# Mixer probabilities turned by diagonal matrices that GpSimd forms, and head outputs produced already turned

### What is the reference?

```python
def masked_probs(s, mask, sink=None):
    ...
    e = jnp.exp(s - m)
    denom = jnp.sum(e, axis=-1, keepdims=True)
    if sink is not None:
        denom = denom + jnp.exp(sink - m)
    return e / jnp.where(denom > 0, denom, 1.0)
...
    for l in range(DEPTH_2):
        h = rmsnorm(x, norm_mix[l])
        ...
        o_a = swa_mixer(...)   # 8 heads of 64, window 128, sinks
        o_b = nsa_mixer(...)   # 8 heads of 64: g0*compressed + g1*selected + g2*windowed
        o_c = mla_mixer(...)   # 8 heads, 96 wide for scores, 64 wide for values
        g = jax.nn.sigmoid(g_br.astype(jnp.float32)).reshape(B, S, N_BRANCH, D).astype(x.dtype)
        merged = (g[:, :, 0] * (o_a @ w_br_a[l])
                  + g[:, :, 1] * (o_b @ w_br_b[l])
                  + g[:, :, 2] * (o_c @ w_br_c[l]))
        x = x + merged @ w_out[l]
        ...
```

### Which lines change?

Each of the 16 steps other than `cmp` now turns its probabilities by a plain matmul against a diagonal matrix that holds 1/sum (times the gate) of every query, one diagonal for each of four heads, in place of the transpose. VectorE works the factors out one step ahead, and GpSimd multiplies them into the identity (`diag`, one buffer, 128 x 512). For `cmp` VectorE multiplies the probabilities by the factor before the turn. The output matmuls change sides: the values (128 x 64) are stationary, the turned probabilities (128 columns) move, and the result lands turned, even heads in lanes 0 to 63 and odd heads in lanes 64 to 127. VectorE copies or adds it unscaled. The turning of `o_a`, `o_b`, `o_c` after the steps is dropped; ScalarE and VectorE split the turned outputs directly.

```diff
-                        turn_probs("layer", step, l)
+                        tag, kbs = step_tag(step), keys_of(step) // P
+                        p4 = PT.ap[:, :].rearrange("p (i b n) -> p i b n", i=4, b=2)
+                        pe.wait_ge(probs.sem, probs.at("layer", tag, l))
+                        pe.wait_ge(diag_ready, len(WEIGHED) * l + WEIGHED.index(step) + 1)
+                        claim(PT, tag, l)
+                        for i in range(4):
+                            for b in range(kbs):
+                                ins = pe.matmul(p4[:, i, b, :], scores[:, n % 2, i, b * P:(b + 1) * P], diag[:, i, :], start=True, stop=True)
+                        ins.then_inc(PT.full, 1)
                         return
-                    pe.wait_ge(probs.sem, probs.at("layer", step_tag(step), l))
+                    pe.wait_ge(blocks_scaled, len(CMP_STEPS) * l + CMP_STEPS.index(step) + 1)
...
+                def turned_output(step, v):
+
+                    tag, kbs = step_tag(step), keys_of(step) // P
+                    claim(O, tag, l)
+                    pe.wait_ge(PT.free, PT.nth("layer", tag, l))
+                    for c in range(2):
+                        for b in range(kbs):
+                            for half in range(2):
+                                ins = pe.matmul(O.ap[half * HD:(half + 1) * HD, c * P:(c + 1) * P], v(2 * c + half, b), probs_t[:, 2 * c + half, b, :],
+                                                start=b == 0, stop=b == kbs - 1)
+                    ins.then_inc(O.full, 1)
...
-                        pe.matmul(O.ap[:, :], probs_t[:, 0, 0, :], cmp_v[:, :, :].rearrange("p h d -> p (h d)"), start=True, stop=True)\
-                            .then_inc(O.full, 1)
+                        v = cmp_v[:, :, :].rearrange("p h d -> p (h d)")
+                        for c in range(KF):
+                            ins = pe.matmul(O.ap[:, c * P:(c + 1) * P], v[:, c * P:(c + 1) * P], probs_t[:, 0, 0, :], start=True, stop=True)
+                        ins.then_inc(O.full, 1)
...
-                for name, src in (("a", o_a), ("b", o_b), ("c", o_c)):
-                    ...
-                    turn_rows(f"o{name}", [lambda tb, k=k, s=src: s[:, tb, k * P:(k + 1) * P] for k in range(KF)], l)
...
-                for name in "ab":
-                    turned("layer", f"o{name}", 2, l)
+                for i, name in enumerate("ab"):
+                    pe.wait_ge(heads_low_ready, 6 * l + 2 * i + 2)
                     product_wide("layer", f"br{name}", (o_high[name], o_low[name]), l)
...
+                    if name == "mem":
+                        for n, step in enumerate(MIXER_STEPS):
+                            if step[0] != "cmp":
+                                pool.wait_ge(inverse_ready, len(WEIGHED) * l + WEIGHED.index(step) + 1)
+                                if step != WEIGHED[0]:
+                                    before = WEIGHED[WEIGHED.index(step) - 1]
+                                    pool.wait_ge(PT.full, PT.nth("layer", step_tag(before), l))
+                                pool.tensor_tensor(diag, ident[:, :].unsqueeze(1).broadcast_to([P, 4, P]),
+                                                   rden[:, n % 2, 0:4].unsqueeze(2).broadcast_to([P, 4, P]), ALU.mult).then_inc(diag_ready, 1)
...
                 for name in "abc":
-                    turned_high(f"o{name}", KF, o_high[name], l)
+                    last = {"a": SWA_STEPS, "b": WIN_STEPS, "c": MLA_STEPS}[name][-1]
+                    act.wait_ge(O.free, O.nth("layer", step_tag(last), l))
+                    for r in range(2):
+                        act.activation(o_high[name][:, 2 * r:2 * r + 2, :], heads_t[name][:, 2 * r:2 * r + 2, :], ACT.Copy).then_inc(x_high.sem, 1)
...
+                    if step[0] == "win":
+                        dve.tensor_tensor(out_t, out_t, sums, ALU.add).then_inc(O.free, 1)
                     else:
-                        finish_step("layer", step, o_c[:, step[2], step[1] * SEQ:(step[1] + 1) * SEQ].rearrange("p (i d) -> p i d", d=HD), l)
+                        dve.tensor_copy(out_t, sums).then_inc(O.free, 1)

                 mixer_mask(0)
                 mixer_mask(1)
+                mixer_inverse(0)
                 for n, step in enumerate(MIXER_STEPS):
-                    if step[0] == "cmp":
-                        total_blocks(n, step)
+                    if n + 1 < len(MIXER_STEPS):
+                        mixer_inverse(n + 1)
                     if n + 2 < len(MIXER_STEPS):
                         mixer_mask(n + 2)
                     mixer_finish(n)
```

More of the change, by code:

```diff
@@ L284, in down_order @@
     return [(half, tb) for tb in range(TB) for half in range(2)]
-LAYER_USES = {"G0": 34, "G1": 33, "S": 29, "P": 30, "O": 45, "X": 30}
+LAYER_USES = {"G0": 34, "G1": 33, "S": 29, "P": 30, "O": 42, "X": 27}
 def two_blocks(nc, t, out):
@@ L459, in two_blocks @@
         cmp_blk = arena[:, at + 2112:at + 3136].rearrange("p (v j n) -> p v j n", v=2, j=16)
-        cmp_tmp = arena[:, at + 3136:at + 3136 + HALF].rearrange("p (h d) -> p h d", d=HD)
-        o_a, o_b, o_c = (view(at + 1024 * i, TB, HALF) for i in range(3))
+        diag = arena[:, at + 3136:at + 3136 + HALF].rearrange("p (i n) -> p i n", n=P)
+        o_a = view(at, TB, HALF)
+        heads_t = {name: view(at + 1024 * i, KF, SEQ) for i, name in enumerate("abc")}
         lat_t = view(at + 1024, 5, SEQ)
@@ L480, in two_blocks @@
         at = S_AT + 3072
-        o_tmp = view(at, 4, HD)
-        at += 256
         mla_v = rot[:, 0, 0:1024].rearrange("p (t n) -> p t n", t=TB)
@@ L621, in two_blocks @@
         rows = Named(sem("rows_ready"), first=(1, ["h_left", "h_right", "gy0", "gy1", "mg0", "mg1", "h2_0", "h2_1"]),
-                     layer=(LAYERS, ["swa", "nsa", "twice", "lat", "mk", "blk", "hcv", "mla_v", "ob", "mem", "merged"]))
+                     layer=(LAYERS, ["swa", "nsa", "twice", "lat", "mk", "blk", "hcv", "mla_v", "mem", "merged"]))
         masked = Named(sem("scores_masked"), first=(1, [step_tag(s) for s in FOX_STEPS]), layer=(LAYERS, [step_tag(s) for s in LAYER_STEPS]))
@@ L627, in two_blocks @@
         g_col_ready, last_used = sem("g_col_ready"), sem("last_used")
+        inverse_ready, blocks_scaled, heads_low_ready = sem("inverse_ready"), sem("blocks_scaled"), sem("heads_low_ready")
+        diag_ready = sem("diag_ready")
+        WEIGHED = [step for step in MIXER_STEPS if step[0] != "cmp"]
         bg_tanhed, cmp_tanhed = sem("bg_tanhed"), sem("cmp_tanhed")
@@ L1321, in mixer_output @@
                         pe.wait_ge(PT.free, PT.nth("layer", step_tag(step), l))
-                        pe.matmul(O.ap[:, :], probs_t[:, 0, 0, :], cmp_v[:, :, :].rearrange("p h d -> p (h d)"), start=True, stop=True)\
-                            .then_inc(O.full, 1)
+                        v = cmp_v[:, :, :].rearrange("p h d -> p (h d)")
+                        for c in range(KF):
+                            ins = pe.matmul(O.ap[:, c * P:(c + 1) * P], v[:, c * P:(c + 1) * P], probs_t[:, 0, 0, :], start=True, stop=True)
+                        ins.then_inc(O.full, 1)
                     elif step[0] == "mla":
-                        output_step("layer", step, lambda s, i, b: mla_v[:, b, (4 * s[1] + i) * HD:(4 * s[1] + i + 1) * HD], l)
+                        turned_output(step, lambda i, b: mla_v[:, b, (4 * step[1] + i) * HD:(4 * step[1] + i + 1) * HD])
                     else:
                         at_v = {"swa": C_AV, "sel": C_VS, "win": C_VW}[step[0]]
-                        output_step("layer", step, lambda s, i, b: proj[:, b, at_v + HD * (i // 2):at_v + HD * (i // 2 + 1)], l)
+                        turned_output(step, lambda i, b: proj[:, b, at_v + HD * (i // 2):at_v + HD * (i // 2 + 1)])
                 mixer_scores(0)
@@ L1397, in _ @@
                 mem_half(0)
-                turned("layer", "oc", 2, l)
+                pe.wait_ge(heads_low_ready, 6 * l + 6)
                 w = split_chunk("brc", KF, D, l)
@@ L3161, in total_blocks, with block_of, mixer_inverse @@
                     st.settle()
+                    dve.tensor_tensor(block_scores(n), block_scores(n), over(rden[:, n % 2, :], CMP), ALU.mult).then_inc(blocks_scaled, 1)
+                def block_of(step, chunks):
+                    return heads_t["b" if step[0] in ("sel", "cmp", "win") else "a" if step[0] == "swa" else "c"][:, chunks, step[2] * P:(step[2] + 1) * P]
                 def finish_blocks(n, step):
-                    tag, o = step_tag(step), o_b[:, step[2], :].rearrange("p (h d) -> p h d", d=HD)
+                    tag, o = step_tag(step), block_of(step, slice(0, KF))
+                    dve.wait_ge(O.free, O.nth("layer", step_tag(MIXER_STEPS[n - 1]), l))
                     dve.wait_ge(O.full, O.nth("layer", tag, l))
-                    dve.tensor_tensor(cmp_tmp, O.ap[:, :].rearrange("p (h d) -> p h d", d=HD), over(rden[:, n % 2, :], HD), ALU.mult).then_inc(O.free, 1)
```

(42 more changed lines are left out.)

### What did one profiled run look like?

How to read it: one execution, slowest core, us unless ns; L and a number is a source line. 1 busy time by engine, 2 the same in 40 slices (tenths; PEclk the granted TensorE clock), 3 DMA queues, 4 the chain that set the end, 5 groups by cost and what they waited for, 6 DMA issues and landing times.

```text
span 1673.5 us, 22371 instructions
## 1 busy us (share of the span) xinstructions
PE 1590.7 (95%) x9359; PEld 1237.3 (74%) x9359; DVE 939.6 (56%) x1374; ACT 654.3 (39%) x960; POOL 27.1 (2%) x89
## 2 busy tenths in 40 slices
PE   5999999989999899999999999999999999999998
PEld 1998655454545377687888899978768878889986
DVE  3876676642222465556675566545466567556653
ACT  2543411111111243556545544335265744543441
POOL 1000010100000000000000000000000000000000
PEclk9999999999999999999999999999999999999999
DMA  9555519979999943333345355545424235435551
GB/s 309 189 186 201 202 52 332 386 289 414 411 423 381 353 142 129 102 137 109 133 152 180 123 192 172 191 154 192 154 76 152 101 130 191 157 130 185 202 181 71
DMA packets 153155, 333.33 MB, mean 199 GB/s; under 512 B 17764, under 2 KB 69222, under 8 KB 140774
## 3 DMA queue, kind: packets, MB, share of 16 engines
q1 hardware_dynamic: 147504, 326.94, 53.9%
q10 hardware_dynamic: 5558, 5.06, 0.9%
HBM read 330.94 MB, written 1.05 MB: 198 GB/s over the span
## 4 chain that ended last, share of the span: by engine, by line
PE 81%; DVE 9%; DMA 4%; ACT 4%; issue 1%; POOL 0%; ACTq 0%; POOLq 0%; DVEq 0%; SPq 0%
PE ps_g L737 19%; PE ps_g L718 15%; PE ps_g L1142 6%; PE ps_g L1282 6%; PE ps_s L1538 4%; PE ps_p L1538 3%; PE ps_o L785 3%; PE ps_g L878 3%; DVE ring_r L2314 2%; PE ps_p L718 2%; PE ps_o L1171 2%; DMA ring<-in_w_mod_dram 1%; PE ps_x L1171 1%; PE ps_p L775 1%; DMA arena<-in_w_up_dram 1%
## 5 line engine op out<-in xcount | busy, mean ns | idle before, releaser
L2314 DVE TENSOR_TENSOR ring_r<-ring,late_w 128x4096 fp32r<-128x4096 f32 (+1 forms) x50 | 216.9, 4339 | 153.3 <-ACT late_w L1876 153.3
L1876 ACT ACTIVATE late_w<-ring 128x4096 fp32r<-128x4096 f32 (+1 forms) x50 | 178.2, 3563 | 126.7 <-PE ps_p L1538 42.8
L737 PE MATMUL ps_g<-hf_high,ring_r 128*128 128x256 f32 x640 | 179.0, 280 | 0.0
L737 PE MATMUL ps_g<-hf_high,late_w 128*128 128x256 f32 x576 | 162.1, 281 | 0.0
L737 PE MATMUL ps_g<-h_t_r,late_w 128*128 128x256 f32 x576 | 161.3, 280 | 0.0
L737 PEld LDWEIGHTS ps_g<-hf_high,ring_r 128*128 128x128 f32 x640 | 122.0, 191 | 0.0
L737 PEld LDWEIGHTS ps_g<-h_t_r,late_w 128*128 128x128 f32 x576 | 108.6, 189 | 0.0
L737 PEld LDWEIGHTS ps_g<-hf_high,late_w 128*128 128x128 f32 x576 | 108.1, 188 | 0.0
L1900 ACT ACTIVATE arena<-arena,neg_max 128x256 f32<-128x256 f32 (+1 forms) x160 | 71.5, 450 | 40.9 <-DVE neg_max L2369 40.9
L1142 PE MATMUL ps_g<-arena 128*64 128x512 f32 x288 | 83.9, 592 | 0.0
L718 PE MATMUL ps_g<-early_w,first_low 128*128 128x512 f32 (+1 forms) x176 | 68.7, 390 | 3.8 <-ACT arena L1862 1.8
(11 more groups left out here) (697 smaller groups left out, 3707.1 us busy)
## 6 DMA issues: line engine op xcount, KB each, us to landing
ring<-in_w_in_dram SPq DMA_DIRECT2D x31, 2048.0 KB, 7.8
ring<-in_w_gate_up_dram SPq DMA_DIRECT2D x44, 1024.0 KB, 7.3
arena<-in_w_down_dram SPq DMA_DIRECT2D x16, 2048.0 KB, 13.1
ring<-in_w_mod_dram SPq DMA_DIRECT2D x10, 2048.0 KB, 11.0
ring<-in_w_down_dram SPq DMA_DIRECT2D x10, 2048.0 KB, 7.9
arena<-in_w_gate_dram SPq DMA_DIRECT2D x16, 1024.0 KB, 13.4
arena<-in_w_up_dram SPq DMA_DIRECT2D x8, 2048.0 KB, 16.1
ring<-in_w_gate_dram SPq DMA_DIRECT2D x8, 2048.0 KB, 14.2
```

The costliest lines, as they stand in the source:

```text
L737: ins = pe.matmul(b.ap[:, (f % 2) * SEQ:(f % 2 + 1) * SEQ], a[:, k, f * P:(f + 1) * P], x[:, k, :], start=k == 0 and i == 0, stop=k == nk ...
L1876: act.activation(high_of(name, rnd)[:, 0:n], ring[:, slot, 0:n], ACT.Copy).then_inc(high_ready.sem, 1)
L2314: dve.tensor_tensor(ring_r[:, slot, 0:n], ring[:, slot, 0:n], high_of(name, rnd)[:, 0:n].bitcast(F32), ALU.subtract).then_inc(low_ready.se ...
```

### How fast was the old version?

| what | value |
|---|---|
| time, median of 3 (lowest to highest) | 1679.89 us (1679.36 to 1680.49) |
| profiled execution's own time | 1675.22 us |
| its span | 1673.5 us |
| mean granted TensorE clock | 0.988 |
| TensorE matmuls busy | 1590.7 us, 95% |
| VectorE busy | 939.6 us, 56% |
| ScalarE busy | 654.3 us, 39% |
| GpSimd busy | 27.1 us, 2% |
| chain that ended last, TensorE's share | 81% |

### Faster or slower?

New time over old: 1.0104, so slower.

The changed kernel took 1697.44 us, median of 6 runs (1691.95 to 1703.21), beside 1680.19 us for the kernel before on the same chip (1678.71 to 1684.24). The ratio is 1.0104, 95% interval 1.0085 to 1.0122: slower by 17 us. The forecast was 1682 us with a range of 1673 to 1690, so the time lies outside it.

A forecast was written before the change was run, and what follows sets the result against it. TensorE was taken to bound the mixer steps, so added matmuls are paid in full. 12 - 7.5 - 3.6 - 1 + 1.3 gave about +1.2 us a layer, +2.4 in all: 1682 us, range 1673 to 1690.

The forecast's parts named there:

- Later diagonals hide behind scores and gate products: Mixer steps after a layer's first turn: GpSimd's diagonals were to cost TensorE no wait; only the first turn's wait was counted.
- The turns: Mixer steps: 96 blocks a layer turned by plain matmul at about 0.24 us, not transpose at 0.11; about +12 us a layer.
- The outputs: Output matmuls: 48 overlapping half-lane pairs at 0.24 to 0.33 us, against 20.7 us a layer; saving 5 to 9, taken 7.5.
- The heads' turning: Last output to first branch product: 5.4 us becomes an estimated 1.8, one ScalarE copy and two VectorE subtractions; -3.6 a layer.
- The compressed steps (-1): Compressed steps: VectorE's chain loses about 1 us.
- the start (+1.3): A layer's first turn waits for the second mask, the reciprocal and GpSimd's diagonal; about +1.3 us.

### Why was the prediction wrong?

**The main cause of the outcome.** The kernel became slower because TensorE waits for the diagonal matrices that GpSimd forms. With the plain turning matmuls kept, but against the constant identity and without the diagonals, the kernel took 1680.9 us, ratio to before 1.0006 (0.9995 to 1.0017); with the diagonals it took 1697.4. The matmuls themselves cost 14.0 us a layer by the chain of waits, but what the change saves pays that back. About half of the 16.5 us between these two kernels hung on one diagonal in each layer, the last: with it formed ahead of VectorE's 4.4 us split of the branch weights the kernel took 1689.5 us.

**The step that failed.** The prediction said "Later diagonals hide behind scores and gate products" and gave the waits 1.3 us a layer, all at the start. Most do hide: in the changed kernel TensorE waits for three of 16 in a layer. The last one doesn't. Its reciprocals stood in VectorE's in-order program behind the 4.42 us split, so GpSimd began at 817.85, the turn at 818.99, and TensorE was idle for 2.80 us. In the kernel before, TensorE turned at once after its output there. In layer 1 of the changed kernel it was idle for 2.80 again and then turned at a granted clock of 0.55 on average, near the lower of its two levels (1.2 of 2.4 GHz), 3.50 us for 1.98. The prediction counted the later diagonals as hidden without a reason for each, and did not follow VectorE's queue to the point where the factor is made.

**The turns, forecast at +12 us a layer.** The prediction put a plain matmul at 0.24 us for a transpose's 0.11, over 96 blocks (12.5 us, taken as 12). The chain has 1.98 us for eight blocks (0.88 before) and 1.09 to 1.13 for nearly every four (0.44), +14.0 over the 16 steps. Mechanism right, 2 us a layer too small, and the turns of four make most of it: they took more than half of an eight. By whole runs the matmuls cost only 15.4 us in both layers over the kernel with transposes put back (1665.5 us), and the traces have three reasons. The transposes there took 1.02 us for eight and mostly 0.59 for four, not 0.88 and 0.44, which is some 4 us in two layers. VectorE's masks set the pace in part of the stage: the chain of waits goes through one at 768.79 us, and with the matmuls it stays on TensorE. And in layer 1 two products near the start ran at a granted clock of 0.65 (5.42 us for 3.85 and 4.48 for 2.98), 3.1 us.

**The outputs, forecast at -7.5 us a layer.** The prediction let two half-lane matmuls overlap at 0.24 to 0.33 us a pair. An output of eight took 1.02 for 1.73 us and one of four 0.59 for 0.84, 0.26 to 0.30 a pair, and this makes -7.7. Right. With all even heads first an output of eight took 1.51 us, and the records of the trace begin in pairs only where even and odd heads meet, so neighbours on different halves of the lanes overlap. The Trainium skill, TensorEngine Tiling (Array Packing), Key Properties, says that different tiles can run weight loads and matmuls in parallel; the trace agrees, with 1.02 against 1.51 us.

**The heads' turning, forecast at -3.6 us a layer.** The prediction dropped it and kept one copy and two subtractions. The stretch between last output and first branch product went from 5.4 to 2.5 us, -2.9. But the 24 dropped transposes had kept TensorE at work there. Now it is idle for 2.5 us, and the first 5 us of the branch product ran at a granted clock of 0.66 in both layers, 1.00 before: 7.4 us for 5.6. So 1.8 of the 2.9 us went back, and nothing in the prediction stood for that. With 22 transposes that nobody reads put into the gap, the clock was 1.00 in both layers and the half product took 5.8 us. The gap alone doesn't decide it: with transposes in place of the turning matmuls and the diagonals, the same gap was followed by 1.00 in both layers.

**The compressed steps (-1) and the start (+1.3).** From the end of the first compressed turn to the end of the first windowed output layer 0 took 21.7 us before and 20.3 after. The turn and the output of a windowed step in it are 0.3 us longer, so the compressed steps gave 1.7; the trace has two idle stretches of TensorE there before, 0.57 and 0.81 us, and none after. At the start, from the last scores ahead of the first turn to the scores behind the third turn, layer 0 took 14.3 us before and 17.1 after. The turns and outputs in it make 1.5 of that, so 1.4 are waits: TensorE was idle once for 1.52 us before and is for 2.83 now, and the later wait there went from 0.39 to 0.61. Both terms had the right sign, off by 0.7 and 0.1 us.

**The sum.** For layer 0: 14.0 - 7.7 - 2.9 - 1.7 + 1.4 + 2.8 for the last wait + 0.2 for the compressed steps' own matmuls = 6.1 us; the two chains have 6.0 (132.4 - 126.4). The slower branch product adds 1.8. Layer 1 adds 7.8 and 1.8. That makes 17.4, and the medians of the runs differ by 17.3; so close a fit is partly chance, as single runs of the changed kernel lie up to 6 us from their median. The forecast had 1.2 a layer. In layer 0 the misses are 2.8 for the last wait, 2.0 for the turns, 1.8 for the clock behind the gap and 0.7 for the heads, against 0.7 that the compressed steps gave more.

**What the runs don't separate.** Between the kernel with the last diagonal moved (1689.5 us) and the one without diagonals (1680.9) lie 8.6 us. By the two chains of waits 5.1 us of them came up in the mixers of layer 0, 2.3 in those of layer 1, and 1.4 in the branch products. From the last scores ahead of the first turn to the scores behind the third turn the two took 19.8 and 14.8 us in layer 0, 17.2 and 14.8 in layer 1. So the waits at the start are worth 2.4 us a layer, and in layer 0 of the kernel with the moved diagonal 2.7 more went to a granted clock of 0.51 behind the first wait. The changed kernel had such a stretch in layer 1 (0.65, 1.5 us). So most of this half, too, is waits at the start and the clock behind them, but no run took the first diagonal's wait away alone, and why the clock falls behind some waits and not others stays open.

### What carries over to other kernels?

A factor that one more engine has to form lies on the path of the one that uses it: follow it back through every in-order queue it passes, VectorE's above all, and look for the longest instruction that may stand ahead of it. When GpSimd is given the work of a tile, see also what VectorE runs at that moment; here a multiply that takes 1.04 us took 5.13. And work removed from a stretch where TensorE waits anyway isn't pure gain: behind the gap of 2.5 us that it left here, the clock took back 1.8 of the 2.9 us saved.

### What did the runs show of the hardware?

**GpSimd stands still beside a VectorE instruction with two SBUF operands.** When the reciprocals were moved ahead of VectorE's split (4.40 us, f32 minus its rounded part, both in SBUF), GpSimd's 128x512 multiply began 0.16 us after it and took 5.13 us in place of 1.04, 0.9 us past the split's end; layer 1 had 5.13 us too. With the split held back until the multiply was done both had their own times, 1.04 and 4.42. The Trainium skill, SBUF — State Buffer, SBUF: two separate sides, says that GpSimd and a VectorE instruction with two SBUF inputs take one port pair in turns, for the whole instruction, and that the later one blocks; the trace agrees, since 4.40 + 1.04 is 5.4 and the two began 0.16 us apart and ended after 5.3. In the changed kernel itself all 32 multiplies took 1.04 us, so there the order of the queue cost the time, not the port.

**The granted clock fell behind gaps of 1.5 to 2.9 us, not always.** Behind the 2.80 us wait for the last diagonal the turn took 2.02 us at 1.00 in layer 0 and 3.50 at 0.55 in layer 1 of the same execution. The 2.5 us gap ahead of the branch product was followed by 0.66 in both layers of the changed kernel; with matmuls against the constant identity the half product took 5.86 us in layer 0 and 7.39 in layer 1 behind gaps of the same length, and with transposes 5.86 and 5.80. The kernel before has a clock of 0.66 too, at the start of layer 1's mixers (1234.4 to 1239.4 us), behind a gap of 1.51 us; in layer 0 it didn't fall behind one of 1.52.

**A plain matmul turn costs more than twice the transpose.** A 128x128 f32 block took 0.25 us by matmul in a turn of eight and 0.27 in a turn of four, 0.11 by transpose before and 0.13 with transposes put back behind the half-lane outputs (eight in 1.02 us).

**Half-lane matmuls begin in pairs.** With 128x64 stationary operands that write lanes 0 to 63 and 64 to 127 in turn, the records begin 7 ns apart, and pairs 109 ns apart; with 128x128 operands they begin one by one, 110 to 113 ns apart. An order that puts all matmuls of one half first loses the pairing except in the middle: 1.51 us for eight in place of 1.02, and nothing for four.
